# Forgetting attention: the maxima enter the turned scores as eight rows, and the log gates are summed with (head, block) rows

**Profile.** The page is one execution under the profiler, slowest core; times in us unless marked ns, Lnnn a source line. Parts: engine busy times, 40 slices in busy tenths (PEclk is TensorE's granted clock), DMA queues, the critical chain, the costliest instruction groups (busy, mean ns, idle before and its releaser), DMA issues.

```text
span 2299.0 us, 29340 instructions
## 1 busy us (share of the span) xinstructions
PE 2187.5 (95%) x11216; PEld 1852.2 (81%) x11216; DVE 1205.1 (52%) x1525; ACT 861.0 (37%) x1321; POOL 551.7 (24%) x292
## 2 busy tenths in 40 slices
PE   4899999999999899999899979999999999999996
PEld 4678888988888788898778868888888888877885
DVE  6963332453443634333435463566666667667734
ACT  3136554112022343323323123446546546544311
POOL 1322221323432122222233322111111111111520
PEclk9999999999999899999999989999999999999998
DMA  8112212111441211111131121111111011013201
GB/s 341 55 46 74 73 64 81 49 46 47 157 155 38 98 46 37 37 37 37 37 147 46 37 101 56 38 49 40 39 55 46 27 55 55 18 46 111 73 19 73
DMA packets 36661, 154.60 MB, mean 67 GB/s; under 512 B 4161, under 2 KB 4161, under 8 KB 35810
## 3 DMA queue, kind: packets, MB, share of 16 engines
q1 hardware_dynamic: 23840, 93.52, 11.7%
q10 hardware_dynamic: 12738, 59.87, 7.4%
HBM read 128.15 MB, written 21.04 MB: 65 GB/s over the span
## 4 chain that ended last, share of the span: by engine, by line
PE 84%; DVE 10%; issue 3%; ACT 2%; DMA 0%; DVEq 0%; SPq 0%; ACTq 0%
PE psG L321 22%; PE psG L323 21%; PE psG L322 21%; PE psA L2130 2%; PE psA L2112 1%; PE psA L2111 1%; PE psA L2128 1%; PE psA L2127 1%; PE psA L2012 1%; PE psA L321 1%; PE psA L2086 1%; PE psA L323 1%; PE psA L322 1%; DVE M L1043 1%; PE psA L2095 1%
## 5 line engine op out<-in xcount | busy, mean ns | idle before, releaser
L321 PE MATMUL psG<-AH,WH 128*128 128x512 f32 x2092 | 849.5, 406 | 39.2 <-DVE AL L999 12.3
L322 PE MATMUL psG<-AL,WH 128*128 128x512 f32 x2092 | 823.8, 394 | 0.0
L323 PE MATMUL psG<-AH,WL 128*128 128x512 f32 x2092 | 823.5, 394 | 0.0
L308 POOL TENSOR_SCALAR WH<-RAW 128x1024 fp32r<-128x1024 f32 x144 | 165.9, 1152 | 1659.9 <-PE psG L321 1183.3
L321 PEld LDWEIGHTS psG<-AH,WH 128*128 128x128 f32 x2092 | 398.1, 190 | 121.1 <-issue 26.4
L323 PEld LDWEIGHTS psG<-AH,WL 128*128 128x128 f32 x2092 | 397.1, 190 | 87.1
L322 PEld LDWEIGHTS psG<-AL,WH 128*128 128x128 f32 x2092 | 398.8, 191 | 68.3
L310 POOL TENSOR_TENSOR WL<-RAW,WH 128x1024 fp32r<-128x1024 f32 x144 | 386.0, 2680 | 12.0
L2413 DVE TENSOR_TENSOR FTL<-PF,FTH 128x512 fp32r<-128x512 f32 x192 | 112.8, 587 | 118.7 <-ACT FTH L2288 115.6
L2281 ACT ACTIVATE PF<-psA,PB 128x512 f32<-128x512 f32 x192 | 111.5, 581 | 81.2 <-PE psA L2114 45.6
L2423 DVE RECIPROCAL FDR<-psA 64x128 f32<-64x128 f32 x128 | 118.1, 939 | 32.1 <-PE psA L2130 30.5
(11 more groups left out here) (358 smaller groups left out, 3042.5 us busy)
## 6 DMA issues: line engine op xcount, KB each, us to landing
RAW<-w_tiles SPq DMA_DIRECT2D x144, 512.0 KB, 3.5
gates<-SIG ACTq DMA_DIRECT2D x16, 512.0 KB, 2.9
park<-X ACTq DMA_DIRECT2D x2, 4096.0 KB, 11.5
CB<-fox_c ACTq DMA_DIRECT2D x16, 512.0 KB, 4.4
X<-xT SPq DMA_DIRECT2D x4, 1024.0 KB, 12.1
WADA_SCALE<-w_ada SPq DMA_DIRECT2D x1, 4096.0 KB, 24.0
WADA_SHIFT<-w_ada SPq DMA_DIRECT2D x1, 4096.0 KB, 34.1
WADA_GATE<-w_ada ACTq DMA_DIRECT2D x1, 4096.0 KB, 16.4
```

The source lines that it names most:

```text
L308: nc.gpsimd.tensor_scalar(WH[:, i, :], RAW[:, i % RAW_SLOTS, :], 1.0, 0.0, ALU.mult, ALU.add).then_inc(w_high, 1)
L321: first = nc.tensor.matmul(out, wh, xh, start=start, stop=False)
L322: nc.tensor.matmul(out, wh, xl, start=False, stop=False)
L323: return first, nc.tensor.matmul(out, wl, xh, start=False, stop=stop)
```

**Old kernel.**

- median of three runs: 2299.39 us
- the profiled execution's own time: 2300.81 us
- its span in the profile: 2299.0 us
- granted TensorE clock, mean: 0.981
- TensorE (PE) busy: 2187.5 us, 95%
- VectorE (DVE) busy: 1205.1 us, 52%
- ScalarE (ACT) busy: 861.0 us, 37%
- GpSimd (POOL) busy: 551.7 us, 24%
- the chain that ended last: PE 84%, DVE 10%, issue 3%, ACT 2%

**Task.**

```python
def fox_attention(q, k, v, log_f):
    # logit[t,s] = q_t.k_s / sqrt(d) + c[t] - c[s], c = cumsum(log f)
    c = jnp.cumsum(log_f, axis=-1)                      # (heads, 1024)
    for each block of 128 queries (qb, its cb):
        logits = einsum('bhqd,bhkd->bhqk', qb, k) * scale + cb[..., :, None] - c[..., None, :]
        probs = softmax(where(causal, logits, -inf), axis=-1)
        out = einsum('bhqk,bhkd->bhqd', probs, v)
```

**Change tried.** The maxima of one head are turned by one transpose of a 128x8 tile into an 8x128 tile. ScalarE writes that tile eight times into eight rows of `FX2`, each time into other 128 columns and scaled by a column of the identity, so that the other seven rows are zero there; eight rows of `FKB` are -1. The log gates are laid out as tokens by (head, block), summed inside each block by one product, and the totals of earlier blocks, from a second product with one column, are added by ScalarE as a bias. The table `PB` of exponent biases and `NCT` change their layout with it.

```diff
-    LFT, NCT = sb("LFT", [P, NB, FOX_HEADS], 220), sb("NCT", [P, NB, FOX_HEADS], 220.5)
+    LFT, NCT = sb("LFT", [P, FOX_HEADS, NB], 220), sb("NCT", [P, FOX_HEADS, NB], 220.5)
...
-    def max_row(r):
-        return slice(64 * (1 - r), 64 * (1 - r) + 1)
+    def max_rows(r):
+        return slice(64 * (1 - r), 64 * (1 - r) + NB)
...
-        for n in range(NB):
-            for m in range(n + 1):
-                l = nc.tensor.matmul(psA[0:FOX_HEADS, 2 + n // 4, (n % 4) * P:(n % 4 + 1) * P], LFT[:, m, :],
-                                     mat("causal_sum" if m == n else "ones"), start=(m == 0), stop=(m == n))
-        l.then_inc(f_turned, 1)
+        nc.tensor.matmul(psA[:, 2, 0:P], LFT[:, :, :].rearrange("p h n -> p (h n)"), mat("causal_sum"), start=True, stop=True).then_inc(f_turned, 1)
         v, gate = list(gemm_slices(pe, *fox_tile(0, 2))), list(gemm_slices(pe, *fox_tile(0, 3)))
         pe_fox_sums(pe, 0, 0)
-        for cut in v[:4]:
-            cut()
-        pe_fox_sums(pe, 0, 1)
-        for cut in v[4:6]:
+        for cut in v[:3]:
             cut()
         pe.wait_ge(f_high, 1)
-        for n in range(NB):
-            l = nc.tensor.transpose(psA[:, 2, n * FOX_HEADS:(n + 1) * FOX_HEADS], CF[0:FOX_HEADS, n * P:(n + 1) * P],
-                                    mat("ident")[0:FOX_HEADS, 0:FOX_HEADS])
-        l.then_inc(f_turned, 1)
+        nc.tensor.matmul(psA[:, 3, 0:1], mat("carry_sum"), CF[:, P - 1:P], start=True, stop=True).then_inc(f_turned, 1)
+        pe_fox_sums(pe, 0, 1)
+        for cut in v[3:6]:
+            cut()
+        pe.wait_ge(f_high, 2)
+        nc.tensor.transpose(psA[:, 2, 0:P], CF[:, :], mat("ident")).then_inc(f_turned, 1)
         pe_fox_spread(pe, 0, 0)
...
             pe.wait_ge(fmax_ready, p * N_S + NB * (r + 1))
-            for n in range(NB):
-                l = nc.tensor.transpose(psA[:, 2 + n // 4, (n % 4) * P:(n % 4 + 1) * P],
-                                        NMX[:, r * NB + n:r * NB + n + 1].to_broadcast([P, P]), mat("ident"))
-            l.then_inc(fm_full, 1)
+            nc.tensor.transpose(psA[0:NB, 2, 0:P], NMX[:, r * NB:(r + 1) * NB], mat("ident")).then_inc(fm_full, 1)
...
         act_fox_raw(act, 0, 0)
+        act.wait_ge(f_turned, 2)
+        nc.scalar.activation(CF[:, :], psA[:, 2, 0:P], ACT.Copy).then_inc(f_high, 1)
         act_fox_raw(act, 0, 1)
-        act.wait_ge(f_turned, 2)
-        nc.scalar.activation(CF[fs, :], pair(1)[fs, :], ACT.Copy).then_inc(f_high, 1)
-        act.wait_ge(f_high, 1)
-        act.dma_start(fox_c, CF[fs, :]).then_inc(c_stored, 16)
+        act.wait_ge(f_turned, 3)
+        alink(nc.scalar.activation(CARRY[:, :], psA[:, 3, 0:1], ACT.Copy))
+        nc.scalar.activation(CF[:, :], CF[:, :], ACT.Identity, bias=CARRY[:, :]).then_inc(f_high, 1)
+        act.wait_ge(f_high, 2)
+        act.dma_start(fox_c.rearrange("h (n t) -> (h n) t", t=P), CF[:, :]).then_inc(c_stored, 16)
         act_fox_root(act, 0)
...
             act.wait_ge(fm_full, p * 2 + (r + 1))
-            nc.scalar.activation(FX2[max_row(r), r, :], pair(1)[max_row(r), :], ACT.Copy).then_inc(fm_ready, 1)
+            for n in range(NB):
+                l = nc.scalar.activation(FX2[max_rows(r), r, n * P:(n + 1) * P], psA[0:NB, 2, 0:P], ACT.Copy, scale=mat("ident")[0:NB, n:n + 1])
+            l.then_inc(fm_ready, 1)
...
-            nc.vector.memset(FKB[max_row(r), r, :].bitcast(F32), -1.0)
+            nc.vector.memset(FKB[max_rows(r), r, :].bitcast(F32), -1.0)
...
+        "carry_sum": (r // NB == c // NB) & (r % NB < c % NB),
```

More of the change, by code:

```diff
@@ L55 @@
 N_ROWS = 2056
-MAT = {n: i for i, n in enumerate(["ident", "ones", "head_ones", "decay_sum", "spare", "causal_sum",
+MAT = {n: i for i, n in enumerate(["ident", "ones", "head_ones", "decay_sum", "carry_sum", "causal_sum",
                                    "hide_all", "hide_prev", "hide_cur", "causal_w"])}
@@ L1856, in build @@
     PF = sb("PF", [P, 2, HALF], 188)
-    CF = sb("CF", [P, S], 160)
+    CF, CARRY = sb("CF", [P, P], 200), sb("CARRY", [P, 1], 200.5)
     FTH, FTL = sb("FTH", [P, 2, HALF], 192, F32R), sb("FTL", [P, 2, HALF], 204, F32R)
@@ L1867, in build @@
     FN = [Y[:, KC - 1, :], sb("FN_K", [P, S], 196)[:, :]]
-    LFT, NCT = sb("LFT", [P, NB, FOX_HEADS], 220), sb("NCT", [P, NB, FOX_HEADS], 220.5)
+    LFT, NCT = sb("LFT", [P, FOX_HEADS, NB], 220), sb("NCT", [P, FOX_HEADS, NB], 220.5)
     FHIDE = sb("FHIDE", [P, P], 221, F32R)
     FREC = sb("FREC", [P, 2, 2 * NB], 221.5)
-    NMX, PB, FSPARE = sb("NMX", [P, 2 * NB], 221.625), sb("PB", [P, NB, 2], 221.6875), sb("FSPARE", [P, 1], 221.75)
+    NMX, PB, FSPARE = sb("NMX", [P, 2 * NB], 221.625), sb("PB", [P, 2, NB], 221.6875), sb("FSPARE", [P, 1], 221.75)
     N_S = 2 * NB
@@ L2253, in act_fox_gates @@
         act_fox_raw(act, 0, 0)
+        act.wait_ge(f_turned, 2)
+        nc.scalar.activation(CF[:, :], psA[:, 2, 0:P], ACT.Copy).then_inc(f_high, 1)
         act_fox_raw(act, 0, 1)
-        act.wait_ge(f_turned, 2)
-        nc.scalar.activation(CF[fs, :], pair(1)[fs, :], ACT.Copy).then_inc(f_high, 1)
-        act.wait_ge(f_high, 1)
-        act.dma_start(fox_c, CF[fs, :]).then_inc(c_stored, 16)
+        act.wait_ge(f_turned, 3)
[3 more added lines that the diff above has]
+        act.dma_start(fox_c.rearrange("h (n t) -> (h n) t", t=P), CF[:, :]).then_inc(c_stored, 16)
         act_fox_root(act, 0)
-        act.wait_ge(f_turned, 3)
-        nc.scalar.activation(NCT[:, :, :].rearrange("p n h -> p (n h)"), psA[:, 2, 0:NB * FOX_HEADS], ACT.Copy, scale=-1.0).then_inc(nct_ready, 1)
+        act.wait_ge(f_turned, 4)
+        nc.scalar.activation(NCT[:, :, :].rearrange("p h n -> p (h n)"), psA[:, 2, 0:NB * FOX_HEADS], ACT.Copy, scale=-1.0).then_inc(nct_ready, 1)
         act.wait_ge(c_stored, 16)
@@ L2280, in exp @@
                 act.wait_ge(ft_ready, p * N_P + (j - 1))
-            nc.scalar.activation(PF[:, j % 2, 0:w], psA[:, j % 2, 0:w], ACT.Exp, bias=PB[:, n, r:r + 1], scale=-1.0).then_inc(fexp_done, 1)
+            nc.scalar.activation(PF[:, j % 2, 0:w], psA[:, j % 2, 0:w], ACT.Exp, bias=PB[:, r, n:n + 1], scale=-1.0).then_inc(fexp_done, 1)
         def high(j):
@@ L2375, in dve_fox_gates @@
         dve.wait_ge(f_turned, 1)
-        nc.vector.tensor_copy(LFT[:, :, :].rearrange("p n h -> p (n h)"), psA[:, 0, 0:NB * FOX_HEADS]).then_inc(f_ready, 1)
+        nc.vector.tensor_copy(LFT[:, :, :], psA[:, 0, 0:NB * FOX_HEADS].rearrange("p (n h) -> p h n", n=NB)).then_inc(f_ready, 1)
         for r in range(2):
@@ L2432, in divide @@
             nc.vector.tensor_tensor(y, psA[hs, 2 + r, :], FDR[hs, :], ALU.mult).then_inc(fo_read, 1)
-        nc.vector.tensor_copy(PB[:, :, :], NCT[:, :, bass.ds(p * 2, 2)])
+        nc.vector.tensor_copy(PB[:, :, :], NCT[:, bass.ds(p * 2, 2), :])
         for i in range(NB):
@@ L2642, in _matrices @@
         "decay_sum": np.where(r <= c, 1.0 / GLA_NORMALIZER, 0.0),
-        "spare": np.zeros((P, P)),
+        "carry_sum": (r // NB == c // NB) & (r % NB < c % NB),
         "causal_sum": r <= c,
```

**Forecast.** TensorE was taken to bound the stage, running its fixed order nearly without a gap. Gates -7.4, pairs +3.7 and last pair -0.9 us sum to -4.6 us, 2294.8 us; predicted was 2295.0 us, between 2290.5 and 2303.

**Effect.** About level: a run takes 0.19% less time than it did.

| | before | after |
|---|---|---|
| median of 20 runs | 2300.63 us | 2295.38 us |
| lowest and highest | 2297.63 to 2303.89 | 2290.76 to 2302.02 |
| ratio, with its 95% interval | | 0.9981 (0.9973 to 0.9989) |
| span of the traced execution | 2299.0 us | 2292.3 us |
| TensorE busy | 2187.5 us | 2173.7 us |

The kernel is 0.19% faster by the ratio, which is worked out from the single runs and is not the quotient of the two medians; 2295.0 us was forecast. The medians differ by 5.25 us and the two traces by 6.7 us, and the changed kernel spreads over 11.3 us where the one before spreads over 6.3 us. What follows explains the first difference and part of the second.

The account below looks back on a forecast made before the run.

Parts of the forecast that it names:

- The cost in the pairs: Seven pairs of heads: the two `row` steps were to add 0.5 us in each, +3.7 us in all.
- The gates: Log-gate sums: 72 products (about 7.3 us) and seven narrow transposes (0.5 us) go, against one product and a wait: -7.4 us.
- The eight copies: ScalarE in each `row`: eight copies of 0.37 us, neighbours overlapping by about 0.1 us, take 2.26 us instead of 1.02 us.
- The `row` steps: Each pair: the first `row`, ahead of the V split, costs 0.43 us, the second about 0.1 us; +0.5 us a pair.
- The last pair: Last pair of heads, where the `row` transposes ran at half the granted clock: dropping them gives about -0.9 us.
- The strongest way to the other side: Copies without overlap take 2.96 us, each `row` 0.7 us more, time 2305 us; slower by over 0.2% had 0.17.

**Why the prediction was right, and what it missed.**

The time came out as forecast: 2295.0 us were predicted and 2295.38 us measured, ratio 0.9981 with a 95% interval of 0.9973 to 0.9989. **The cause of the gain is the gates' stage.** The 72 products that summed the log gates, and seven small transposes, left TensorE's fixed order at a place where nothing else held it back. From the transposes that turn the log gates to the last maximum of the first head the traces show 45.35 us before and 37.74 us after, 7.61 us less. With only this part of the change the stage is 37.74 us again in one trace (and 42.51 us in a second, see below), and with only the other part 45.35 us again.

That the number came within 0.4 us is partly luck. The forecast added up -7.4, +3.7 and -0.9 us to -4.6 us; the two traces show -7.61, +2.11 and -1.20 us, together -6.7 us. The cost in the pairs was put 1.6 us too high. Against that stands a loss by TensorE's clock in some executions, for which the forecast had no term; the traced execution of the changed kernel, 2294.1 us, is one without it in the gates' stage. And the forecast started from 2299.39 us, the median of three runs, where twenty runs gave 2300.63 us.

Point by point:

- **The gates, forecast -7.4 us: right where the clock holds, -7.61 us.** TensorE starts the sums of squares as soon as ScalarE's square ends, VectorE and ScalarE behind it keep up, and 7.6 us go. What the forecast left out is TensorE's clock. The 8 us of dense products had stood between stretches of waits and two-column products. Without them TensorE's granted clock falls to 0.50 (1.2 GHz) for about 10 us in some executions. With the new sums alone, two traces of the same program show the stage at 37.74 us with the clock at 1.00, and at 42.51 us with the clock at 0.50: 4.8 of the 7.6 us are given back. The Trainium skill, "TensorE: Matmul & The Clock Gate", Part 1 (the HAM clock gate), says that the gate goes by how busy TensorE has been recently and that it passes the full or the half rate. The two levels agree, 1.00 and 0.50; that these two traces have the same instructions and waits in the stage, and yet differ, shows that the stage alone does not decide.
- **What the clock does to the times.** It is part of why the changed kernel's 20 times reach from 2290.8 to 2302.0 us, and it fits the medians differing by 5.25 us where the traces differ by 6.7 us. Nine of the 20 lie at 2297.6 us and above, eight of these with a mean granted clock of 0.977 to 0.979 and one with 0.980, while the other eleven have 0.981 to 0.984. Another part of the spread arises ahead of the gates, in code that the change doesn't touch: over eight traces the gates' stage starts between 1403.64 and 1408.22 us. Ten products with no use, put into the waits and between the small products, narrowed the times: with the new sums alone from a spread of 9.0 us to 5.6 us, with the median going from 2297.34 to 2294.99 us, though they cost 1.4 us themselves; with the whole change from 11.3 to 4.3 us, with the median as it was (2295.38 and 2295.41 us). The kernels with and without them did not run side by side.
- **The eight copies, forecast to overlap by about 0.1 us and to take 2.26 us in all: the overlap was right, and they measured 2.11 us.** ScalarE's one copy of a head's maxima became eight small ones. One takes 0.344 us in the mean, where 0.37 us was assumed, so they start every (2.11 - 0.344) / 7 = 0.252 us. The Trainium skill, "ScalarE: Activation LUTs", What ACT_TABLE_LOAD costs, has back-to-back ACTIVATEs overlap by about 93 ns; the trace agrees, 344 - 252 = 92 ns. By the same section one such copy would take about 0.39 us (an estimate: 186 ns, 93 ns for the scale operand, 107 ns for 128 elements); measured are 0.344 us, on eight partitions, and the measurement decides.
- **The `row` steps, which bring a head's 1024 maxima from columns into rows, forecast +0.5 us a pair: the mechanism was right, the size was 0.3 us.** The `row` of a pair's first head stands ahead of ScalarE's and VectorE's split of the turned V into two parts, and TensorE, though it drops seven transposes (0.82 us), waits 0.69 us for the copies and 0.52 us for the split where it waited 0.36 us: +0.27 us, where 0.43 us was forecast. The difference is what the copies took less than assumed (2.11 us, not 2.26). The second head's `row` costs 0.05 us, not 0.1 us. The period from pair to pair went from 83.79 to 84.09 us. The first of the two waits, for the copies themselves, was not in the forecast, which spoke of the wait for the split alone. With the eight rows of maxima alone the kernel took 1.0006 of the time before (0.9997 to 1.0015). With the copies moved behind the split's copy on ScalarE, and the rest of the change kept, the period fell to 82.87 us and the ratio to 0.9948: the place of the copies is the cause, not ScalarE's time in all.
- **The last pair, forecast -0.9 us: the number came near (-1.20 us), but not by what was forecast.** The forecast put it down to fewer transposes at the half clock. From the first head's last maximum to the second's the last pair took 18.42 us before and 17.22 us after. But with the old transposes and the new gates it took 16.93 and 16.98 us in two traces, so it is not the dropped transposes: there the same eight transposes ran at the full clock (1.09 us, against 1.92 us in the trace before). The new `row` by itself costs 0.3 us there as in every pair. In the trace before the clock had been at 1.00 and fell again during a wait of 1.86 us, to a mean of 0.57 in the 4 us in which the maxima and V were turned; in the second trace of the new sums alone TensorE waits the same 1.86 us at the same place and the clock stays at 1.00. That the change itself moves the clock there is not shown, so these 1.2 us may be the chance of one trace.
- **The strongest way to the other side, copies that don't overlap, at 2305 us:** it did not happen, as the 2.11 us show.

What stays open: the share of executions in which the clock falls in the gates' stage, and whether all of the upper group is this fall. The mean clocks say so for most of them; only two traces show the fall itself, one of the new sums alone and one of the change with its copies moved. What moves the start of the gates' stage by up to 4.6 us is open, too.

**What to carry to other kernels.**

- Work taken off the bounding engine pays only where nothing is waited for next: 8 us of products at the gates brought 7.6 us in the traces, and 13.1 us of transposes ahead of a chain through ScalarE and VectorE brought nothing and cost 0.3 us a pair. Where a longer side job stands ahead of what the bounding engine needs next, change their order: here that was worth 1.2 us a pair.
- A dense stretch can be what keeps TensorE's clock up. When it is removed, look at the granted clock of what is left in more than one trace, and at the spread of the times, not the median alone.
- A single trace of each kernel can differ by more than the change: here the same program had spans of 2288.0 and 2297.0 us.

**What the runs showed of the hardware that was not expected.**

- The granted clock fell although TensorE never stood idle for over 0.4 us in the stretch ahead of it. In the second trace of the new sums alone it had done, from 1408.22 us, sixteen-column transposes (0.67 us), a wait (0.38), two products of 128 columns (0.49), a wait (0.24) and sixteen products of two columns (1.95), then six products of 512 columns at nearly full pace; the seventh took 0.63 us instead of 0.39. The first trace has the same instructions and waits and kept 1.00 throughout.
- At the half level the sixteen two-column products took 3.55 us instead of 1.93, and the 512-column ones 0.63 us instead of 0.39.
- Ten products of 512 columns placed among them cost 1.4 us and not their 2.3 us (0.227 us from start to start): 0.62 us of them filled waits, and the rest of the difference is not accounted for.
